# The depthwise convolution of all four blocks on VectorE, and a ninth slot for rows of V

**Trace summary.** One profiled execution on the slowest core, in us unless ns is written; L12 is line 12 of the kernel. 1 busy time (PEld: TensorE's weight loads), 2 busy tenths in 40 slices (PEclk: granted clock), 3 DMA queues, 4 the chain that ended last, 5 costly groups with the idle time before them and its releaser, 6 DMA issues.

```text
span 1747.1 us, 15370 instructions
## 1 busy us (share of the span) xinstructions
PE 1205.3 (69%) x4668; PEld 473.7 (27%) x4668; DVE 1033.1 (59%) x3053; ACT 391.4 (22%) x918; POOL 980.5 (56%) x1044
## 2 busy tenths in 40 slices
PE   6987468898656659688665678689565657555455
PEld 2454122453211123353221123344221112111111
DVE  0432846676556665766655676675665775766641
ACT  1342012451310031452210031443210021001000
POOL 2001556556566656656666766655565666767663
PEclk8998679899777779889977889899787787878777
DMA  9998999999999999999999999989999999999996
GB/s 372 402 394 329 405 409 406 382 331 375 399 385 409 406 343 408 408 339 380 407 395 409 406 396 407 397 291 330 360 387 409 388 380 390 409 363 381 376 372 239
DMA packets 189411, 662.88 MB, mean 379 GB/s; under 512 B 21458, under 2 KB 21811, under 8 KB 189330
## 3 DMA queue, kind: packets, MB, share of 16 engines
q0 software_dynamic: 148240, 538.63, 79.6%
q1 hardware_dynamic: 41090, 123.27, 18.3%
HBM read 660.78 MB, written 1.05 MB: 379 GB/s over the span
## 4 chain that ended last, share of the span: by engine, by line
PE 28%; DVE 20%; DMA 19%; issue 11%; another core or an unknown queue 9%; POOL 8%; ACT 4%; SPq 0%; DVEq 0%; POOLq 0%; ACTq 0%
DMA ring<-in_u_tab,uidx 12%; PE y L1781 11%; DVE ring L1307 9%; DMA ring<-in_v_tab,vidx 5%; POOL ring L679 4%; POOL ring L692 4%; PE m L1474 3%; PE qb L1721 3%; PE m L1672 2%; DMA wo<-in_w_ada 1%; ACT rows L860 1%; DVE junk L1283 1%; PE m L1616 1%; DVE eidf L1285 1%
## 5 line engine op out<-in xcount | busy, mean ns | idle before, releaser
L1781 PE MATMUL y<-ring,place 128*32 128x512 f32 x2048 | 621.8, 746 | 295.0 <-DMA ring<-in_v_tab,vidx 174.2
L1307 DVE SCALAR_TENSOR_TENSOR ring<-ring,hp 128x1024 f32<-128x1024 f32 x512 | 614.8, 1215 | 290.5 <-DMA ring<-in_u_tab,uidx 188.0
L679 POOL DMA_INDIRECT ring<-in_u_tab,uidx x512 | 486.3, 950 | 445.7 <-DVE ring L1307 181.7
L692 POOL DMA_INDIRECT ring<-in_v_tab,vidx x512 | 484.3, 946 | 273.7 <-issue 143.3
L1781 PEld LDWEIGHTS y<-ring,place 128*32 128x32 f32 x2048 | 123.5, 125 | 634.9 <-issue 629.6
L1721 PE MATMUL qb<-wpq,hT 128*128 128x512 f32 (+1 forms) x272 | 124.1, 598 | 20.0 <-DMA wpq<-in_w_pq 18.3
L1474 PE MATMUL m<-win,hT 128*128 128x480 f32 x186 | 87.2, 608 | 5.8 <-ACT hT L770 2.4
L920 ACT ACTIVATE cdiag<-cst,wdT 128x128 f32<-128x128 f32 x186 | 61.7, 393 | 78.4 <-PE m L1672 53.9
L977 ACT ACTIVATE gexp<-best,nbest 128x16 f32<-128x16 f32 x32 | 9.8, 308 | 305.9 <-DVE nbest L1274 208.2
L1721 PEld LDWEIGHTS qb<-wpq,hT 128*128 128x128 f32 x272 | 50.9, 199 | 93.8 <-issue 89.0
L1672 PE MATMUL m<-cdiag,hc 128*128 128x128 f32 x372 | 57.3, 294 | 6.8 <-issue 6.8
(11 more groups left out here) (244 smaller groups left out, 1206.8 us busy)
## 6 DMA issues: line engine op xcount, KB each, us to landing
ring<-in_w_ada SPq DMA_DIRECT2D x35, 1024.0 KB, 11.7
wpq<-in_w_pq SPq DMA_DIRECT2D x28, 1024.0 KB
win<-in_w_in SPq DMA_DIRECT2D x31, 720.0 KB
wo<-in_w_o SPq DMA_DIRECT2D x20, 512.0 KB
ring<-in_u_tab,uidx POOLq DMA_INDIRECT x512
ring<-in_v_tab,vidx POOLq DMA_INDIRECT x512
win<-in_w_ada SPq DMA_DIRECT2D x7, 1024.0 KB, 24.1
wo<-in_w_ada SPq DMA_DIRECT2D x6, 1024.0 KB, 18.7
```

The lines of the kernel that those rows point to most:

```text
L679: nc.gpsimd.indirect_dma_start(out=ring[:, n % UR, :], out_offset=None, in_=u_flat, in_offset=bass.IndirectOffsetOnAxis(ap=uidx[:, g % 2, ...
L692: nc.gpsimd.indirect_dma_start(out=ring[:, slot, :], out_offset=None, in_=v_flat, in_offset=bass.IndirectOffsetOnAxis(ap=vidx[:, g % 3, ru ...
L1307: v.scalar_tensor_tensor(ring[:, n % UR, :], ring[:, n % UR, :], 1.0, HP[:, :], ALU.mult, ALU.mult, accum_out=dots[:, g % 2, k:k + 1]).the ...
L1781: e = mm(Y[n][lo:lo + QUAD, :], place[:, g % 2, run_of(k), :], ring[:, V_PLACES[g * TOPK + k][0], n * 512:(n + 1) * 512], start=g % PH == ...
```

**Starting point.**

| | before |
|---|---|
| time, median of 3 runs | 1749.32 us (1745.65 to 1752.35) |
| profiled execution, its own time / its span | 1748.9 us / 1747.1 us |
| busy: PE, DVE, ACT, POOL | 1205.3, 1033.1, 391.4, 980.5 us (69%, 59%, 22%, 56%) |
| moved by DMA | 662.88 MB, mean 379 GB/s |

**Task.**

```python
h = x * (1 + sc1) + sh1;  proj = h @ w_in[l]
o_mla  = mla_attention(...)                        # 8 heads, causal
h_c    = a * sigmoid(gate)                         # 256 channels
h_c    = depthwise_causal_conv(h_c, w_dw, width=31) + b_dw
o_conv = silu(layer_norm(h_c)) @ w_pw + b_pw
o_swa  = swa_attention(...)                        # 4 heads, window 128
x = layer_norm(ALPHA * x + (1 + gt1) * (concat(o_mla, o_conv, o_swa) @ w_o))
h = x * (1 + sc2) + sh2
# PEER: per token and head the 16 best of 128*128 experts
a = gelu(h . u_tab[e]);  y = sum(gate * a * v_tab[e])  # 2 * 16 * 8 rows of 4 KB per token
x = layer_norm(ALPHA * x + (1 + gt2) * y)
```

**Patch.** The convolution of every block is made on VectorE, two taps of both channel halves per slot, in the 16 slots from 30.2 of the mixing part on; its sums lie in the input-weight buffer, and TensorE transposes them into a shared bank at slot 51.4. The diagonals and their handshakes go. Their room, with some more, becomes a ninth V slot. Three of the six loads of the second modulation are issued, and used, in earlier slots. In the last layer norm of the last block the gain is multiplied in before the inverse deviation, all on VectorE, and its output is stored in two halves.

```diff
-VR = 8
+VR = 9
-DIAGS = 9
-FIRST_TAPS = tuple((30.2 + j, 2 * j, 2 * j + 2) for j in range(10)) + tuple((45.2 + 0.2 * j, ...) for j in range(3))
-TAP_STEP = 3
-TAP_SLOT = 31.2
+TAP_STEP = 2
+TAP_SLOT = 30.2
-SECOND_SLOT = (BASE[0] + 41.5, BASE[0] + 56.9, BASE[0] + 77.5, -35.5, -24, -12)
+SECOND_SLOT = (BASE[0] + 41.5, BASE[0] + 56.9, BASE[0] + 73.5, -35.5, -35, -18)
...
-                (TAP_SLOT if m else 51.4, 53.3, "cv"), ...
+                (51.4, 53.3, "cv"), ...
-        cdiag = sb("cdiag", [P, DIAGS, P])
+        conv = view(win, 6528, 2 * CC, P).rearrange("p (a b) c -> p a b c", a=2)
...
 # SyncE, stores
-                    sp.wait_ge(s["out_ready"], t + 1)
-                    sp.dma_start(out[0, t * P:(t + 1) * P, :], xs[:, t, :]).then_inc(s["out_stored"], 16)
+                    for n in range(t + 1):
+                        cut = slice(n * 512, (n + 1) * 512) if t else slice(0, D)
+                        sp.wait_ge(s["out_ready"], t + n + 1)
+                        sp.dma_start(out[0, t * P:(t + 1) * P, cut], xs[:, t, cut]).then_inc(s["out_stored"], 16)
...
 # ScalarE, second_norm
-                normalise(xs[:, t, :], xs[:, t, :], stat[:, 14:18]).then_inc(s["xn_out"], 1)
+                if last:
+                    f(stat[:, 16:17], stat[:, 14:15], ACT.Sqrt).then_inc(s["xn_out"], 1)
+                else:
+                    normalise(xs[:, t, :], xs[:, t, :], stat[:, 14:18]).then_inc(s["xn_out"], 1)
...
 # ScalarE, convolution: the diagonals
-                def diagonals(j0, j1):
-                    for j in range(j0, min(j1, CONV_STEPS)):
-                        ...
-                        f(cdiag[:, q % DIAGS, :], ident, ACT.Copy,
-                          scale=wdT[:, n, 1 + k:2 + k]).then_inc(s["diag_ready"], 1)
...
 # VectorE, second_norm
-                if l == LAYERS - 1:
+                if m == BLOCKS - 1:
+                    yield b + 5
+                    dve.wait_ge(s["ln_in"], 32)
+                    dve.wait_ge(s["ln_stats"], xn_count(2, m))
+                    chain(v.scalar_tensor_tensor(xt, xt, stat[:, 15:16], last_rows[:, 0, :], ALU.add, ALU.mult))
+                    chain.sync()
+                    dve.wait_ge(s["xn_out"], xn_count(2, m))
+                    for n in range(2):
+                        cut = slice(n * 512, (n + 1) * 512)
+                        v.scalar_tensor_tensor(xt[:, cut], xt[:, cut], stat[:, 16:17], last_rows[:, 1, cut],
+                                               ALU.mult, ALU.add).then_inc(s["out_ready"], 1)
+                elif l == LAYERS - 1:
...
 # VectorE, convolution
-            def first_convolution(b):
-                for at, k0, k1 in FIRST_TAPS:
-                    ...
             def convolution(m, b):
-                if m == 0:
-                    yield from first_convolution(b)
+                def tap(k, n, to):
+                    by, rows_ = wdT[:, n, 1 + k:2 + k], hc[:, n, k:k + P]
+                    if k == 0:
+                        return v.tensor_scalar(to, rows_, by, wdT[:, n, 0:1], ALU.mult, ALU.add)
+                    if k == 1:
+                        return v.tensor_scalar(to, rows_, by, None, ALU.mult)
+                    return v.scalar_tensor_tensor(to, rows_, by, to, ALU.mult, ALU.add)
+                for j in range(0, TAPS, TAP_STEP):
+                    yield b + TAP_SLOT + j // TAP_STEP
+                    if j == 0:
+                        taken(dve, ("wd", m // TB * TB))
+                        taken(dve, ("glu", m))
+                    chain.sync()
+                    for k in range(j, min(j + TAP_STEP, TAPS)):
+                        for n in range(CC):
+                            chain(tap(k, n, conv[:, k % 2, n, :]))
+                chain.sync()
+                v.tensor_tensor(conv[:, 0, :, :], conv[:, 0, :, :], conv[:, 1, :, :], ALU.add).then_inc(s["conv_made"], 1)
                 yield b + 52.8
...
 # TensorE, convolution
-                if m == 0:
-                    yield b + 51.4
-                    pe.wait_ge(s["conv_made"], 1)
-                    ...
-                else:
-                    yield from taps(m, b)
+                yield b + 51.4
+                pe.wait_ge(s["conv_made"], m + 1)
+                bank = fill(("cv", m))
+                for n in range(CC):
+                    e = tr(bank[:, n * P:(n + 1) * P], conv[:, 0, n, :], ident)
+                filled(e, ("cv", m))
...
-            def taps(m, b):
-                yield b + TAP_SLOT
-                conv = fill(("cv", m))
-                for j in range(CONV_STEPS):
-                    ...
-                    mm(conv[:, n * P:(n + 1) * P], hc[:, n, k:k + P], cdiag[:, q % DIAGS, :],
-                       start=False, stop=False).then_inc(s["diag_used"], 1)
```

More of the change, by code:

```diff
@@ L85 @@
 HELD_BY = {0: "ot0", 6: "ot1", 4: "pw"}
-DIAGS = 9
-FIRST_TAPS = tuple((30.2 + j, 2 * j, 2 * j + 2) for j in range(10)) + tuple((45.2 + 0.2 * j, 20 + 4 * j, min(24 + 4 * j, TAPS)) for j in range(3))
-TAP_STEP = 3
-TAP_SLOT = 31.2
-CONV_STEPS = CC * TAPS
-TAP_SLOTS = -(-CONV_STEPS // TAP_STEP)
+TAP_STEP = 2
+TAP_SLOT = 30.2
 BASE = (-140, 0, PH * TOPK + LAG, 2 * PH * TOPK + LAG)
 LAST_SLOT = TURNS * TOPK
-SECOND_SLOT = (BASE[0] + 41.5, BASE[0] + 56.9, BASE[0] + 77.5, -35.5, -24, -12)
+SECOND_SLOT = (BASE[0] + 41.5, BASE[0] + 56.9, BASE[0] + 73.5, -35.5, -35, -18)
 LATE_SLOT = (-7, 1)
@@ L202, in bank_uses @@
                 (27, 28, "cn"), (28, 29, "glu" if t else "glu wd"), (30, 30.5, "q0 q1"), (31, 32, "kv0 kv1"),
-                (TAP_SLOT if m else 51.4, 53.3, "cv"), (36, 36.5, "hq0 hq1"), (37, 38, "hk0 hk1"), (39, 40, "s0 s1"),
+                (51.4, 53.3, "cv"), (36, 36.5, "hq0 hq1"), (37, 38, "hk0 hk1"), (39, 40, "s0 s1"),
                 (41, 42, "s2 s3" if t else "s2"), (43, 44, "s4 s5" if t else ""), (54.2, 54.9, "cr"), (55.6, 56.7, "pw"),
@@ L386, in build @@
         eq = view(junk, 0, TOPK // 2, NCAND)
-        first_conv = place[:, 1, :, :].rearrange("p a b -> p (a b)").rearrange("p (a b c) -> p a b c", a=2, b=CC)
         ring_all = ring[:, :, :].rearrange("p s n -> p (s n)")
@@ L454, in run_of @@
             return PER_QUAD * (k % (P // QUAD)) + k // (P // QUAD)
-        def conv_step(j):
-            return j // CC, j % CC
         XN_ORDER = [(1, 0), (1, 1), (2, 0), (1, 2), (2, 1), (1, 3), (2, 2), (2, 3)]
@@ L470, in build @@
         ln_in skr_in wpq_in0 wpq_in1 bank_full0 bank_full1 bank_full2 bank_out0 bank_out1 bank_out2 rms_sums rms_inverse rms_out
-        glu_ready rope_ready max_ready exp_out conv_made diag_ready diag_used conv_stats crow_out ln_stats xn_out h2T_out h_made
+        glu_ready rope_ready max_ready exp_out conv_made conv_stats crow_out ln_stats xn_out h2T_out h_made
         q_half q_made q_out qT_made qT_out s_made s_out picks_ready gate_out idx_ready idx_spread idx_turned vidx_ready
@@ L665, in _ @@
             upto(LAST_SLOT + LAG)
-            sp.wait_ge(s["out_stored"], 16 * TB)
+            sp.wait_ge(s["out_stored"], 16 * (TB + 1))
         @block.gpsimd
@@ L822, in mixing @@
                 yield b + 29
+                if m:
+                    act.wait_ge(s["conv_made"], m)
                 if t:
-                    if m == 1:
-                        act.wait_ge(s["conv_made"], 1)
-                    else:
-                        act.wait_ge(s["diag_used"], CONV_STEPS * (m - 1))
                     chain(copy(hc[:, :, 0:PAD], hc[:, :, P:P + PAD]))
@@ L1108, in mixing @@
                     yield b + 20
-                    if m:
-                        dve.wait_ge(s["diag_used"], CONV_STEPS * (m - 1))
+                    chain.sync()
                     chain(v.memset(hc[:, :, 0:PAD], 0.0))
@@ L1205, in mixing, with convolution @@
                 statistics(xt, D, stat, 14, s["ln_stats"])
[L1207 to L1214, removed]
-            def first_convolution(b):
-                for at, k0, k1 in FIRST_TAPS:
[L1218 to L1224, removed]
+            def convolution(m, b):
+                def tap(k, n, to):
[12 more added lines that the diff above has]
+                    for k in range(j, min(j + TAP_STEP, TAPS)):
                         for n in range(CC):
-                            chain(tap(k, n))
+                            chain(tap(k, n, conv[:, k % 2, n, :]))
                 chain.sync()
-                v.tensor_tensor(first_conv[:, 0, :, :], first_conv[:, 0, :, :], first_conv[:, 1, :, :], ALU.add
-                                ).then_inc(s["conv_made"], 1)
-            def convolution(m, b):
-                if m == 0:
-                    yield from first_convolution(b)
+                v.tensor_tensor(conv[:, 0, :, :], conv[:, 0, :, :], conv[:, 1, :, :], ALU.add).then_inc(s["conv_made"], 1)
                 yield b + 52.8
@@ L1658, in convolution @@
                 filled(e, ("pw", m))
-            def taps(m, b):
-                yield b + TAP_SLOT
-                conv = fill(("cv", m))
```

(4 more changed lines are left out.)

**Forecast.** It took the kernel to be bound by its transfers, losing time where gathers pause in the mixing part; 1749 - 12 - 1 - 2 = 1734 us, with 1738 us taken as likeliest because VectorE's order may hold more, range 1717 to 1759 us.

**Outcome.** Change in run time: +0.69%.

The change makes the kernel slower: 1760.12 us (median of 24 runs, 1752.1 to 1773.12) against 1750.75 us for the kernel before in the same comparison (24 runs). The ratio is 1.0069, 95% interval 1.0049 to 1.0089: about 12 us, where the two medians lie 9.4 us apart. The profiled execution took 1759.0 us and its span is 1757.2 us.

The account below looks back on a forecast made before the run.

Parts of the forecast that it names:

- the moved convolution: Mixing part of blocks 1 to 3: work moved from TensorE and ScalarE to VectorE, net gain 4 us a block, 12 in all.
- the ninth V slot: Buffer of V rows for the gathers: claimed to gain 1 us, as it covers short stalls only.
- the end: Last layer norm: one 1.22 us VectorE pass hidden, ScalarE's scaling gone, less some waits; about 2 us gained.
- the 24: Mixing part, three blocks: gain from TensorE's relief, put at 8 us per block, before the cost of the taps.
- the relief: Mixing part: 62 matmuls per block off TensorE should win back most of VectorE's wait for scores, 8 us per block.
- The cost of the taps: Mixing part: VectorE has 58 us of work where transfers need 42; about 4 us per block lost.
- 13 us of lag per block: Mixing part: six U slots were to cover some 13 us of VectorE's lag behind the transfers.
- the row that it read: Profile row for VectorE's taps, from which it took 62 taps of 347 ns, 21.5 us per block.
- late U slots: Mixing part: VectorE, slowed by the taps, gives U slots back late to GpSimd's gathers; about 4 us per block lost.
- the earlier loads: Loads of the second modulation issued in earlier slots: counted as nothing.
- The strongest way to the other side: Mixing part: VectorE's 58 us in 42 not hidden, U slots 12 us late per block, attention behind taps; near 1760 us.

**Why the prediction was wrong.**

It forecast 1738 us, 11 or 12 faster, from a sum of 12 us gained by the moved convolution, 1 by the ninth V slot and 2 at the end. The kernel became some 12 us slower. Two terms of that sum had the wrong sign, and runs that change each alone show both: the moved convolution costs 7 us, and the ninth V slot costs 5 to 16.

The first cause, the moved convolution. Alone, for blocks 1 to 3, it made the kernel before 7 us slower (ratio 1.0039, 1.0018 to 1.0061), where 12 us were to be won: 24 by taking work off TensorE and ScalarE, less 12 that the taps would cost on VectorE. The step that failed is the 24: the relief was to win back most of VectorE's wait for attention scores, 8 us a block, because the rate of the gathers falls in stretches in which TensorE is busy. With the taps of blocks 1 to 3 left out of the changed kernel, so that TensorE's relief is left (and the ninth V slot), those waits were still 29.4 us, against 41.9 and 35.8 in the two traces of before. They fell to 9.8 us in the changed kernel because VectorE, busy with the taps, came later. So the relief is worth about 10 us in three blocks: 6 to 13 by these waits, 8 to 11 by the length of the mixing stretches (387.5 us against 395.9 and 398.5), and 13 as the 20 us that the taps cost less the 7 us that the move loses. It may be more, up to some 20, if the ninth V slot costs its full 16 us without the taps too, which was not tried. The trace of before already held the counterexample: in block 2 TensorE was busy for all of 710 to 730 us at 407 and 408 GB/s.

What holds the rest of the loss in these stretches was not isolated. Without the taps TensorE still stood 12.8 us, or 25.5 with a wait whose releaser the profile does not name, before ScalarE's exponentials of the attention (11.3 us before). Its granted clock there was lower too, 0.83, 0.83 and 0.84 of full speed in the three blocks against 0.91, 0.87 and 0.89 before, and a matmul on V rows took 757, 739 and 728 ns against 647, 677 and 661; no run shows what that costs.

The cost of the taps was put at 12 us in all, after the six U slots had hidden 13 us of lag per block. It measured 20 us: 1771.34 us with all taps (and block 0's in their former slots), 1751.40 without those of blocks 1 to 3. Here the prediction was wrong in the other direction about the work itself. It took 62 taps of 347 ns, 21.5 us a block; but taps overlap, the row that it read has 58 of them in 16.6 us of busy time, and VectorE's work grew by 47 us, not 64.5. Less work than forecast cost more time. In block 1 VectorE was busy 98% of 320 to 370 us, and the rate fell to 292 GB/s in a stretch with TensorE busy for 0.27 us of 10. But with the move alone GpSimd waited 187.9 us for U slots over the span, hardly more than before (181.7 and 186.6), so that the taps lose their time by late U slots, as the prediction had it, is not shown.

A tap of 128 elements per partition takes 345 ns, a dot product of 1024 takes 1215. The Trainium skill, VectorE: DVE Perf Modes, in the section on the TRN2 errata, says that operations that read SBUF pay a fixed cost per instruction, which weighs most on small operands. This trace agrees: eight times the elements take 3.5 times as long.

The second cause, the ninth V slot, was counted as a gain of 1 us, since more buffer should cover more stalls. It costs. On one chip the changed kernel took 1778.36 us and the same with eight V slots 1762.38 us, 16 us less; over all comparisons the ratios to the kernel before are 1.0069, 1.0116 and, with block 0's taps in their former slots, 1.0083 with nine, 1.0038 and 1.0023 with eight. In the comparison that gave the result, that leaves some 5 to 8 of the 12 us to the ninth slot, with wide intervals.

The traces show where. In four traces with nine V slots VectorE stands 85 to 98 us before the indices and coefficients that TensorE turns for it; in the six with eight V slots it is 31 to 59 us. GpSimd issues U and V in one strict order, so a full V ring was also what kept the U rows, and with them VectorE, from running ahead of TensorE. On that chip GpSimd's idle time before V gathers fell from 277.9 to 256.0 us with the ninth slot, and that before U gathers rose from 449.2 to 493.2 us. The gathers do not pause while VectorE stands: at most 8 us of GpSimd's waits for U slots fall into these stands in any trace. They pause after it. Within 20 us after a stand GpSimd waits 37 to 59 us for U slots with nine V slots, and 8 to 23 us with eight V and six U slots; outside these times it is 163 to 181 us in all nine traces, nine V slots or eight. So the U waits that the ninth slot adds follow the stands, which fits VectorE running ahead, standing, and then giving its U slots back late. No run changed that link alone, and the traces do not show why a stand with eight V slots is followed by so much less.

That U slots are the scarce thing is shown by the same room given to a seventh U slot in place of the ninth V slot: it made the changed kernel 26 us faster (1752.14 against 1778.36 us on one chip), and faster than the kernel before (ratio 0.9958, 0.9935 to 0.9982). GpSimd's wait for VectorE's U slots fell from 221.6 to 135.3 us. Since that kernel has fifteen slots in all as the changed one has, the room itself, or where it lies, is not what costs.

The rest of the sum: the end won 2.2 us, as forecast (12.2 to 10.0 us from the last matmul). Nothing speaks against counting the earlier loads as nothing, but they were not tried alone: the changed kernel with eight V slots, which has them and the shorter end, measures 1.0038 and 1.0023, not apart from 1.0039 for the convolution alone, with intervals of 0.2% either way. The trace after starts its first dot product at 179.4 us, the two of before at 171.4 and 175.3; putting block 0's taps back in their former slots did not mend that (180.0) and did not make the kernel faster (ratio 1.0083). Why fifteen slots go with a later start (178.3 to 182.3 us, against 171.4 to 176.7 with fourteen) was not tried, but the latest start, 182.3 us, is that of the fastest of these kernels with the whole convolution, the one with seven U slots.

The strongest way to the other side was named, the taps not hidden and an end near 1760 us. That the end came there is in part luck: in the case named the taps do it all, and measured alone the move costs 7 us and the ninth slot, which the prediction counted as a gain, the rest. The range, to 1759, was cut just short of the case that it named.

**What to carry to other kernels.**

A busy engine in a stretch that loses time is worth relieving only by what a run without its work would gain; price both sides, what the move gives back and what it adds, by leaving each out before moving the work to an engine that runs another in-order stream. Count which buffer the producer waits for before handing out room: here a slot for the ring that was not short cost 16 us on one chip and about 6 in two other comparisons, and the same slot for the short ring gained 10.

**What the runs showed that was not expected.**

More buffer made a transfer-bound kernel slower: 1762.38 us with eight V slots, 1778.36 with nine, and 1752.14 with the fifteenth slot given to U. VectorE's waits for attention scores fell from 41.9 to 9.8 us, and the kernel was slower all the same: an engine that comes later finds less to wait for. The kernel before itself took 1750.75, 1758.16 and 1760.57 us (medians) in three comparisons, so that kernels of different comparisons can't be set side by side in microseconds at this size of effect.
